# Expert weights loaded by contraction half, and the 32 by 32 blocks of a triangular inverse turned on VectorE

## What was changed

The gate and up weights of an expert are no longer held one in a slot each, but by halves of the contraction: one slot has rows 0 to 511 of gate and up, the other rows 512 to 1023. Each half has a semaphore of its own, which TensorE awaits ahead of that half's products, and an event of its own that lets the next expert's half be loaded. An expert's two transfers of 2 MB become four of 1 MB. In the inverse, X after levels 1 to 4 (nonzero only in 32 by 32 diagonal blocks) is turned by VectorE, straight from XX to XT_; after level 5 it is still turned by TensorE and copied by ScalarE. The waits for the next pair's work move with it. Some semaphores are also merged (`cond_ready` into `cond_stage`, four `pre` events into two).

```diff
@@ moe_weights
-        GATE_SLOT, UP_SLOT, DOWN_SLOT = (2, 1), (4, 3), (5, 0)
+        HALF_SLOT, DOWN_SLOT = ((2, 4), (1, 3)), (5, 0)
...
-                    eng.wait_ge(moe_ev["gated"], upto)
-                    if v == 1:
-                        eng.tensor_tensor(SS[:, 61:62], ident[:, 0:1], ident[:, 0:1], ALU.mult)
-                        eng.drain()
-                for s, w in ((GATE_SLOT[v], moe_w_gate), (UP_SLOT[v], moe_w_up)):
-                    eng.dma_start(slots[:, s, :, :], w[n, e].rearrange("(k p) n -> p k n", p=P)).then_inc(w_gu[v], 16)
+                for half, read in enumerate((moe_ev["half_gated"], moe_ev["gated"])):
+                    if p > 0:
+                        eng.wait_ge(read, upto)
+                        if v == 1:
+                            eng.tensor_tensor(SS[:, 61:62], ident[:, 0:1], ident[:, 0:1], ALU.mult)
+                            eng.drain()
+                    for at_k, w in ((0, moe_w_gate), (4, moe_w_up)):
+                        eng.dma_start(slots[:, HALF_SLOT[v][half], at_k:at_k + 4, :],
+                                      w[n, e, 512 * half:512 * half + 512, :].rearrange("(k p) n -> p k n", p=P)
+                                      ).then_inc(w_gu[v][half], 16)
@@ moe_pe
-            def gate_up(v):
-                for k in range(KD):
-                    x = mHGT[v][:, (k % 4) * P + SUB * (k // 4):(k % 4) * P + SUB * (k // 4) + SUB]
-                    for f in range(2):
-                        mm = pe.matmul(PS[SUB * f:SUB * f + SUB, 2 + v, :].rearrange("p (a n) -> p a n", a=2), x,
-                                       slots[:, GATE_SLOT[v]:UP_SLOT[v] + 1:2, k, 256 * f:256 * f + 256],
-                                       start=(k == 0), stop=(k == KD - 1))
-                mm.then_inc(ev["gated"], 1)
+            def gate_up(v, loaded):
+                for half in range(2):
+                    pe.wait_ge(w_gu[v][half], loaded)
+                    for k in range(4 * half, 4 * half + 4):
+                        x = mHGT[v][:, (k % 4) * P + SUB * half:(k % 4) * P + SUB * half + SUB]
+                        for f in range(2):
+                            mm = pe.matmul(PS[SUB * f:SUB * f + SUB, 2 + v, :].rearrange("p (a n) -> p a n", a=2), x,
+                                           slots[:, HALF_SLOT[v][half], k % 4:8:4, 256 * f:256 * f + 256],
+                                           start=(k == 0), stop=(k == KD - 1))
+                    mm.then_inc(ev["half_gated"] if half == 0 else ev["gated"], 1)
...
-                    pe.wait_ge(w_gu[v], o[v] * 32 + 32 * (N_STREAM * n + 1))
-                    gate_up(v)
+                    gate_up(v, o[v] * 32 + 32 * (N_STREAM * n + 1))
@@ pair_pe
             for n in range(2, NL):
-                turn_late = ahead and n in (3, 4)
                 for p in range(4):
                     level_left_pe(pe, i, n, p)
-                    if n == 2 and ahead and p < 3:
-                        pe.wait_ge(rw["zp"], 3 * (i + 1) + p + 1)
-                    if not turn_late:
-                        level_turn_pe(pe, i, n, p)
-                if turn_late:
-                    pe.wait_ge(rw["tanh_w"] if n == 3 else rw["kkrs"], i + 2)
-                    for p in range(4):
-                        level_turn_pe(pe, i, n, p)
+                    if n == NL - 1:
+                        level_turn_pe(pe, i, p)
+                if ahead and n == 2:
+                    pe.wait_ge(rw["zp"], 3 * (i + 1) + 3)
+                if ahead and n == 3:
+                    pe.wait_ge(rw["tanh_w"], i + 2)
+                if n == NL - 1 and ahead:
+                    pe.wait_ge(rw["kkrs"], i + 2)
                 for p in range(4):
                     level_right_pe(pe, i, n, p)
@@ pair_act
-                for p in range(4):
-                    act.wait_ge(rw["xt_turned"], 4 * (5 * i + n - 2) + p + 1)
-                    act.activation(XT_[:, p // 2, p % 2], PS[:, 4 + p, :].rearrange("p (c n) -> p c n", c=4),
-                                   ACT.Copy).then_inc(rw["xt"], 1)
+            for p in range(4):
+                act.wait_ge(rw["xt_turned"], 4 * i + p + 1)
+                act.activation(XT_[:, p // 2, p % 2], PS[:, 4 + p, :].rearrange("p (c n) -> p c n", c=4),
+                               ACT.Copy).then_inc(rw["xt"], 1)
@@ pair_dve
                     dve.tensor_tensor(x, x, PS[:, p, :].rearrange("p (c n) -> p c n", c=4),
                                       ALU.subtract).then_inc(rw["x"], 1)
+                if n < NL - 2:
+                    drain()
+                    for p in range(4):
+                        dve.transpose(XT_[:, p // 2, p % 2].rearrange("p c n -> p (c n)"),
+                                      XX[p].rearrange("p c n -> p (c n)")).then_inc(rw["xt"], 1)
                 if ahead and n == 1:
                     keys_dve(dve, i + 1)
```

More of the change, by code:

```diff
@@ L181, in build @@
         ada_turned, ada_stored = sem("ada_turned"), sem("ada_stored")
-        cond_stage, cond_ready = sem("cond_stage"), sem("cond_ready")
+        cond_stage = sem("cond_stage")
         norm_ev = {k: sem(k) for k in ("rstd_ready", "xn_ready", "xt_turned")}
@@ L193, in build @@
         moe_ev = {k: sem(k) for k in (
-            "hg_loaded", "x_turned", "x_copied", "gated", "tanh", "hidden", "hid_turned", "hid_copied", "down_done",
+            "hg_loaded", "x_turned", "x_copied", "half_gated", "gated", "tanh", "hidden", "hid_turned", "hid_copied", "down_done",
             "o_copied", "o_stored")}
-        w_gu = [sem("w_gate_up_even"), sem("w_gate_up_odd")]
+        w_gu = [[sem("w_first_half_even"), sem("w_second_half_even")], [sem("w_first_half_odd"), sem("w_second_half_odd")]]
         w_dn = [sem("w_down_even"), sem("w_down_odd")]
@@ L211, in ada_pe @@
         def ada_pe(pe):
-            pe.wait_ge(cond_ready, 1)
+            pe.wait_ge(cond_stage, 3)
             for i in range(DEPTH):
@@ L1348, in build @@
         DECAY = [[x.rearrange("p (d c) -> p d c", d=2) for x in split(b, [8, 8, 8])] for b in (oF0, oF1)]
-        pre = {k: sem(f"pre_{k}") for k in ("proj", "stored", "mixed", "four", "four_stored", "four_tok",
-                                            "four_tok_stored", "four_ch")}
+        pre = {k: sem(f"pre_{k}") for k in ("proj", "stored", "mixed", "four", "four_stored")}
         rw = {k: sem(f"rw_{k}") for k in (
@@ L1382, in four_tok_pe @@
                                    start=(t == 0), stop=(t == 1))
-            mm.then_inc(pre["four_tok"], 1)
+            mm.then_inc(pre["four"], 1)
         def four_ch_pe(pe):
-            pe.wait_ge(pre["four_tok_stored"], 1)
+            pe.wait_ge(pre["four_stored"], 2)
             for m in range(2):
@@ L1391, in four_ch_pe @@
                                    FB[:, m, s * L2:s * L2 + L2], start=(s == 0), stop=(s == 1))
-            mm.then_inc(pre["four_ch"], 1)
+            mm.then_inc(pre["four"], 1)
         def odd_pre_act(act):
@@ L1584, in level_left_pe, with level_turn_pe @@
             mm.then_inc(rw["t1"], 1)
-        def level_turn_pe(pe, i, n, p):
-            pe.wait_ge(rw["x"], 4 * (6 * i + n - 2) + p + 1)
+        def level_turn_pe(pe, i, p):
+            pe.wait_ge(rw["x"], 4 * (6 * i + NL - 3) + p + 1)
             for c in range(4):
@@ L1731, in first_pair_act @@
             proj_act(act, 0, 1)
-            act.wait_ge(pre["four_tok"], 1)
-            act.activation(FB, PS[:, 0:2, :], ACT.Copy).then_inc(pre["four_tok_stored"], 1)
+            act.wait_ge(pre["four"], 2)
+            act.activation(FB, PS[:, 0:2, :], ACT.Copy).then_inc(pre["four_stored"], 1)
             tanh_act(act, 0, 0)
@@ L1739, in first_pair_act @@
             exps_act(act, 0)
-            act.wait_ge(pre["four_ch"], 1)
+            act.wait_ge(pre["four"], 3)
             act.activation(CATT[:, 0:2 * L2], PS[:, 7, :], ACT.Copy)
@@ L2310, in _ @@
             dve.drain()
-            dve.tensor_scalar(COND[:, :, 0:2], COND[:, :, 0:2], 0.5, None, ALU.mult).then_inc(cond_ready, 1)
+            dve.tensor_scalar(COND[:, :, 0:2], COND[:, :, 0:2], 0.5, None, ALU.mult).then_inc(cond_stage, 1)
             ada_dve(dve)
```

## The computation

```python
def routed_moe(h, router_w, router_b, w_gate, w_up, w_down):
    ...
    for e in range(N_EXPERTS):
        he = (jax.nn.silu(h @ w_gate[e]) * (h @ w_up[e])) @ w_down[e]
        out = out + gates[..., e:e + 1] * he

def rwkv_scan(decay, k, v, kk, a, s0, r=None):
    def step(S, inp):
        S = (S * w_t[:, :, None, :]
             - jnp.einsum('bhvk,bhk->bhv', S, kk_t)[..., None] * (kk_t * a_t)[:, :, None, :]
             + v_t[..., None] * k_t[:, :, None, :])
        ...
```

## The kernel as it stood

| | us |
|---|---|
| median of 3 runs | 2094.23 (2093.36 to 2098.98) |
| profiled execution | 2086.99 |
| its span | 2085.0 |
| PE busy | 1671.9 (80%) |
| DVE busy | 696.5 (33%) |
| ACT busy | 440.9 (21%) |
| POOL busy | 326.7 (16%) |
| expert products, first and last start | 558.9 to 2048.0 (two stages) |
| left products of the inverse's levels, first and last start | 1048.7 to 1631.3 |

### Its profile

How to read it: one execution, slowest core, us unless ns; L and a number is a source line. 1 busy time by engine, 2 the same in 40 slices (tenths; PEclk the granted TensorE clock), 3 DMA queues, 4 the chain that set the end, 5 groups by cost and what they waited for, 6 DMA issues and landing times.

```text
span 2085.0 us, 25842 instructions
## 1 busy us (share of the span) xinstructions
PE 1671.9 (80%) x10494; PEld 1085.9 (52%) x10495; DVE 696.5 (33%) x1261; ACT 440.9 (21%) x842; POOL 326.7 (16%) x306
## 2 busy tenths in 40 slices
PE   5699899798577777764799999999999886685574
PEld 2257777555332322223478797979798742232121
DVE  0013526422211111114556565656476322110012
ACT  1023323412000000002324242434344210000000
POOL 0002002002110000022341414141413011010001
PEclk8689899897698998887999999999999877888787
DMA  9997002033396699563220202020102054989983
GB/s 375 389 310 197 1 0 83 1 121 121 133 365 235 238 354 345 201 213 103 76 70 5 71 5 71 1 75 1 45 1 82 31 210 161 355 316 347 352 325 130
DMA packets 178635, 339.65 MB, mean 163 GB/s; under 512 B 11504, under 2 KB 69104, under 8 KB 178416
## 3 DMA queue, kind: packets, MB, share of 16 engines
q1 hardware_dynamic: 135664, 202.02, 28.2%
q0 software_dynamic: 28800, 113.25, 15.0%
q10 hardware_dynamic: 14080, 23.08, 3.6%
HBM read 306.87 MB, written 31.46 MB: 162 GB/s over the span
## 4 chain that ended last, share of the span: by engine, by line
PE 46%; issue 28%; DVE 8%; DMA 8%; ACT 4%; POOL 2%; DVEq 2%; POOLq 1%; ACTq 0%; PEldq 0%; SPq 0%; PEld 0%
PE PS L1583 6%; PE PS L1601 6%; DMA slots<-in_ada_w_dram 5%; PE PS L1459 5%; PE PS L395 4%; PE PS L880 3%; PE PS L1590 3%; DMA slots<-in_moe_w_up_dram 2%; PE PS L688 1%; PE PS L866 1%; PE PS L1624 1%; POOL slots L666 1%; PE PS L698 1%; PE PS L445 1%; PE PS L1365 1%
## 5 line engine op out<-in xcount | busy, mean ns | idle before, releaser
L688 PE MATMUL PS<-slots,SCR 128*64 128x512 f32 x1344 | 322.0, 636 | 165.2 <-DMA slots<-in_moe_w_up_dram 165.2
L688 PEld LDWEIGHTS PS<-slots,SCR 128*64 128x64 f32 x1344 | 109.8, 147 | 373.1 <-issue 192.4
L775 DVE SCALAR_TENSOR_TENSOR SCR<-SCR,PS 128x256 f32<-128x256 f32 x42 | 17.7, 421 | 459.1 <-ACT SCR L747 459.1
L747 ACT ACTIVATE SCR<-PS 128x256 f32<-128x256 f32 x42 | 16.1, 384 | 639.9 <-PE PS L688 639.9
L698 PE MATMUL PS<-slots,SCR 128*64 128x512 f32 x672 | 148.8, 594 | 0.7
L1583 PE MATMUL PS<-slots 128*128 128x128 f32 x1152 | 144.8, 275 | 0.0
L1583 PEld LDWEIGHTS PS<-slots 128*128 128x128 f32 x1152 | 137.0, 192 | 6.4 <-DVE slots L2020 3.8
L1601 PE MATMUL PS<-slots 128*128 128x128 f32 x1152 | 134.5, 275 | 0.0
L2013 DVE TENSOR_TENSOR slots<-PS,CST 128x512 f32<-128x512 f32 x144 | 99.0, 691 | 103.6 <-PE PS L1583 101.9
L1601 PEld LDWEIGHTS PS<-slots 128*128 128x128 f32 x1152 | 131.9, 192 | 2.4 <-issue 2.4
L2020 DVE TENSOR_TENSOR slots<-slots,PS 128x512 f32<-128x512 f32 x144 | 98.4, 688 | 68.2 <-PE PS L1601 67.3
(11 more groups left out here) (369 smaller groups left out, 2488.2 us busy)
## 6 DMA issues: line engine op xcount, KB each, us to landing
slots<-in_ada_w_dram SPq DMA_DIRECT2D x24, 2048.0 KB, 19.7
slots<-in_moe_w_gate_dram SPq DMA_DIRECT2D x16, 2048.0 KB, 13.7
slots<-in_moe_w_up_dram SPq DMA_DIRECT2D x16, 2048.0 KB, 22.1
slots<-in_moe_w_down_dram SPq DMA_DIRECT2D x16, 2048.0 KB, 17.3
slots<-in_moe_w_gate_dram POOLq DMA_DIRECT2D x16, 2048.0 KB, 14.5
slots<-in_moe_w_up_dram POOLq DMA_DIRECT2D x16, 2048.0 KB, 24.2
slots<-in_moe_w_down_dram POOLq DMA_DIRECT2D x16, 2048.0 KB, 12.8
hg<-SCR SPq DMA_DIRECT2D x25, 512.0 KB, 6.7
```

Of the source, the lines that this page charges most:

```text
L688: mm = pe.matmul(PS[SUB * f:SUB * f + SUB, 2 + v, :].rearrange("p (a n) -> p a n", a=2), x, slots[:, GATE_SLOT[v]:UP_SLOT[v] + 1:2, k, 256 ...
```

## Expected

It took TensorE's weight waits, with transfers nearly the limit in the second stage, to bound the expert stages, and TensorE, then VectorE, the inverse. Gains of 42 us (17 plus 25) and 8 us gave 2046 us, between 2015 and 2078.

## On the chip

Faster: a run takes 1.7% less time than it did.

The kernel with the change took 2059.32 us (median of 4, 2057.59 to 2062.50) against 2093.89 us (2093.36 to 2098.98): a ratio of 0.9831, 95% interval 0.9812 to 0.9851, 35 us less. The profiled execution took 2059.03 us with a span of 2057.2 us. So stages are compared by their own lengths: an expert stage from its first transpose of rows to its last down product, the inverses from the first left to the last right product. Each length comes from one profiled execution.

A forecast was written before the change was run, and what follows sets the result against it.

The forecast's parts named there:

- 42 us from the experts' weights: Both expert stages: 17 us in the second plus 25 us in the first, from earlier start and earlier slot release.
- 8 us from the inverse: Inverse: transposes moved to VectorE gain at level 2 of five pairs and about 1 us a level in the last.
- 9 waits of 3 us: First expert stage: each of TensorE's 9 waits for gate and up weights shortens by 3 us, put down as 25 us.
- 32 matmuls a product: Expert stages: a gate and up product is 32 matmuls of about 0.24 us net, 7.7 us, so half is 3.8 us.
- a hole of 10 us in the transfers: Second expert stage: 10 of each 40 us run at 231 GB/s; filling gives 2.5 us over 7 periods, 17 us.
- a half slot released 3.8 us early: Expert stages: half the slots come free half a gate and up product earlier, 3.8 us, so transfers can fill the hole.
- the forecast had 0.69 us: Inverse: price of one 128x512 VectorE transpose, taken from a neighbouring operation; four a level make 2.7 us.
- the 1 us forecast: Inverse, last pair: each level gains about 1 us, as no decay work for a next pair loads VectorE.
- their levels 3 to 5: Inverse, five of six pairs: no gain, as VectorE with decay work needs about 29 us against TensorE's 28.8 us.
- The way to the slower side: Inverse and expert stages: 1.4 us transposes add 42 us, halves give only 20 us, about 2108 us; slower by over 0.3%: 0.07.

## Review

### Why the prediction was right, and where a step of it missed

The forecast was 2046 us (2015 to 2078): faster, with 42 us from the experts' weights and 8 us from the inverse. The measured 2059.32 us lies in the range and on the forecast side, 13 us above. The terms do not add up exactly: 9 waits of 3 us are 27 us and not 25, and 2094 less 50 is 2044 and not 2046; its 32 matmuls a product are 16 with two records each, and the 7.7 us of the product stand.

**The main cause of the 35 us.** Most of them come from the experts' weights (22.8 us alone), the rest from the inverse (10.3 us alone). TensorE starts on the first half of an expert's gate and up weights while the second still travels, and that shortens the first expert stage by 21 us; the VectorE transposes shorten the inverses by 10.8 us. Each was measured alone: the halves 2071.93 us, the transposes 2084.49 us, against 2094.75 us of before on the same chip. That it is the start and not the earlier refilling is shown by two kernels that differ from the change in one of them. With both halves awaited ahead of the product, but released apart, the kernel took 2078.95 us, within the intervals the same as the 2084.49 us of the transposes alone, and the first stage 365.0 us, as long as before the change. With the halves awaited apart and released together it took 2035.67 us, 48.8 us less than the transposes alone, and the first stage 339.2 us.

**The first expert stage: right.** The forecast took 3 us for each of 9 waits, put down as 25 us. The stage gained 21.1 us (17.0 us with the halves alone), and TensorE's wait for gate and up weights there fell from 76.3 to 44.4 us. Of these 31.9 us, 4.8 us came back as waits for down weights, of which there were none before.

**The second expert stage: the step that missed.** The forecast filled part of a hole of 10 us in the transfers, in every 40 us, for 17 us in all; it was 0 (310.7 us before, 311.9 us after), and 4.6 us with the halves alone (306.1 us). The forecast took it that a half slot released 3.8 us early is a load issued 3.8 us early. For the odd stream it isn't: between GpSimd's wait and its load stands a drain, and that drain did not end until GpSimd's own loads in flight had landed. The lines show it: the multiply ahead of the drain ran at 1776.84, and the load came at 1791.42, 0.6 us after TensorE had been let go by the landing of the load before. Before the change an expert had two such holds (164.7 us in the stage), after it three (230.6 us), since the release by halves brings a drain more. With the drains replaced by a semaphore, and nothing else changed, the load followed its multiply after 0.30 us, the second stage took 286.2 us and the kernel 2029.09 us, 30 us less than the change. That kernel's 287 us window carries 339 GB/s where the change has 311, so the transfers' rate was not what bounded the stage of the change. Without the drains it nearly is: over 220 us of the stage the transfers have a share of 1.00, at 365 GB/s.

The Trainium skill, "DMA: Bandwidth & Descriptors", section "Issuing engines are not separate DMA queues", says that issuing from several engines saves only the sequencer's time to initiate a transfer, which is usually small beside the transfer. This trace agrees for the issue itself, 0.75 to 0.85 us on GpSimd for a 1 MB load; the time ahead of the issue, 230.6 us in one stage, is another thing and was the larger one here.

**What was already in the trace of before.** The same hold stood in the list of waits of the second stage: 139.3 us in 7 times ahead of the down weights' loads, with "issue" as what ended it. A gap named "issue" on an engine that has just been released is no free time. The forecast has no term for it. With whole gate and up weights and the transposes of the change, replacing the drains gave 25.4 us (2084.49 to 2059.11 us).

**Early release and early start pull apart.** Releasing the halves together, with one hold fewer, was 23.6 us faster than the change (2035.67 us) and made the second stage 18.8 us shorter than before the change. That this is near the 17 us of the forecast is luck: the forecast had them from half slots released early, and here no slot is released before its whole product is done. Its rate still rose from 312 to 333 GB/s. So TensorE's earlier start alone is worth about what the forecast had for both together (42 us; 48.8 us measured), while the earlier release turned into the third hold, which took 23.6 us back. Without drains, start and release by halves are worth 30.0 us together. What the early release alone is worth without drains was not measured.

**The inverse: right, 8 us forecast, 10.8 us measured.** A VectorE transpose of 128x512 took 0.62 us within a row of four (2.49 us for the four); the forecast had 0.69 us. In the last pair the level fell from 8.90 to 7.78 us, 1.1 us against the 1 us forecast, four times. The other five pairs gave (10.8 - 4.5) / 5 = 1.3 us each, where 0.8 us was forecast. The forecast had no gain in their levels 3 to 5, since VectorE needs 29 us for them where TensorE took 28.8 us: in one such pair they took 28.9 us after (right products from 1167.27 to 1196.18) and 28.8 us before (1185.35 to 1214.14). Of TensorE's transposes 42 us were taken out of the stage (24 levels of 1.75 us), and 31 us came back. TensorE's weight loads for the right products now wait 26.1 us for VectorE's masks, and those for the left products 7.3 us for its subtractions, 33 us together where it was 3.8 us before. In those five pairs VectorE works almost without a gap there, 9.7 us in each of two windows of 10 us. The Trainium skill, "VectorE: DVE Perf Modes", section "The three transpose paths", says that VectorE turns 32 by 32 blocks only and writes to SBUF; the program uses it just up to level 4, where the inverse is zero outside such blocks, and the level that crosses them still has its 96 TensorE transposes.

**The way to the slower side** was a transpose of 1.4 us, and halves worth only 20 us because transfers bound the stages. The transpose took 0.62 us. The halves alone did give only 22.8 us (2094.75 to 2071.93 us), but not for that reason: replacing the drains took another 25.7 us from the second stage.

### What to carry to other kernels

When a load is cut so that a product can start on its first part, ask two questions apart: when the reader may start, and when the slot may be refilled. Here the first gave the gain and adding the second cost 24 us, because the issuing engine paid for it with one more drain. Before counting on an earlier issue, look in the waits of the engine that issues for idle time put down to "issue" right after its release, and replace a drain that only orders a small instruction by a semaphore on that instruction.

### What the runs showed of the hardware

The load behind a drain on GpSimd with loads of its own in flight came up to 24.2 us after the multiply, and 0.6 us after the landing of those loads where TensorE awaited it (18 of 18 waits for gate and up weights in the second stage, 7 before and 11 after the change). In the first expert stage, 24 us after the last load had been issued, which left none in flight (that load's kind took 12.8 us at most there from issue to landing), it came after 0.65 us:

```profile
665.84 0.18 POOL L665 TENSOR_TENSOR SS<-CST 128x1 f32<-128x1 f32 x1 [23.18 <-PE PS L694]
666.67 0.78 POOL L668 DMA_DIRECT2D slots<-in_moe_w_gate_dram  x1 [0.65 <-issue]
```

That the number or size of loads in flight is no limit of its own is shown by the first expert's five loads, 6 MB, issued within 4.1 us, and by the kernel without drains. Loads from SyncE, which has no drain, showed no such hold: in the second stage after the change all its 21 waits ahead of loads (253.1 us) ended with a product of TensorE.
